# A hybrid encoder step on eight cores: the first pair's key products are made input tile by input tile, between the value products

### Which function is being tuned?

```python
h = rmsnorm(x, g_mix_pre)
qkvu = jnp.einsum("btd,de->bte", h, w_in)     # 1024 -> 4 x 512
q, k, v = (heads of 64) ; u = qkvu[..., 3 * D_ATTN:]
attn, pool, state = mixer(q, k, v, u)         # band attention (bias, softmax) | trailing means and maps
x = x + rmsnorm(jnp.einsum("bte,ed->btd", jnp.concatenate([attn, pool], -1), w_out), g_mix_post)
hf = jnp.einsum("btd,df->btf", rmsnorm(x, g_ff_pre), w_ff1)
x = x + rmsnorm(jnp.einsum("btf,fd->btd", jnp.square(jax.nn.relu(hf)), w_ff2), g_ff_post)
ple = jax.nn.sigmoid(x @ w_ple_gate) * (p @ w_ple)
x = x + rmsnorm(ple, g_ple_post)
```

### What does the change do?

The first pair's key weights leave the ring for a place of their own (`k0_raw`, `k0_hi`, `k0_lo`) and are loaded and split in three parts, of 1, 3 and 4 input tiles. TensorE makes each input tile's key products right after its value products, into columns 0 to 335 of banks 6 and 7. The sums of squares over partitions go to three pieces: bank 5 from column 128, and what banks 6 and 7 have free behind column 336. As the first key tile no longer counts in the ring, every later weight tile up to the output weights has another slot, and other earlier users to wait for; SyncE's order of loads is the same but for where it stops between the early loads.

```diff
@@ -74,9 +74,13 @@
 POST = (G_MIX_POST, G_FF_POST, G_PLE_POST)
 
 FIRST_TILES = 2
+SPLIT_AT = (0, 1, 3)
 FIRST_X = C_KEYS + FIRST_TILES * P
 
 WARM_UP = 9
+
+KEY_PARTS = ((0, 1), (1, 4), (4, 8))
+SUM_PARTS = ((0, 346, 5, 128), (346, 522, 6, HALF_KEYS), (522, XC, 7, HALF_KEYS))
 
 PIECES = ((0, 1), (1, 2), (2, 4), (4, 6), (6, 8))
 
@@ -90,7 +94,7 @@
 
 
 def slots_before(r):
-    return sum(2 if t in SPLIT else 1 for t in range(r))
+    return sum(2 if t in SPLIT else 1 for t in range(r) if t != W_K0)
 
 
 def slot_of(r):
@@ -99,13 +103,13 @@
 
 def arrivals(r):
 
-    return len([t for t in range(r + 1) if slot_of(t) == slot_of(r)])
+    return len([t for t in range(r + 1) if t != W_K0 and slot_of(t) == slot_of(r)])
 
 
 def last_user(r):
 
     mine = {slot_of(r)} | ({slot_of(r) + 1} if r in SPLIT else set())
-    return max(t for t in range(r) if mine & ({slot_of(t)} | ({slot_of(t) + 1} if t in SPLIT else set())))
+    return max(t for t in range(r) if t != W_K0 and mine & ({slot_of(t)} | ({slot_of(t) + 1} if t in SPLIT else set())))
 
 
 def build(nc, x_t, p_t, w_stream, vecs, w_pool, state_t, inv_n, bias_p, bias_s_in, cache_k, cache_v,
@@ -171,6 +175,9 @@
     prob = [late(f"prob{s}", [KEYS]) for s in range(2)]
     xg_own = at("xg_own", [KT, U_COLS], ("late", o))
     v_raw = [at(f"v_raw{i}", [KT * P], ("late", o + 4 * KT * U_COLS + i * SLOT)) for i in range(W_K0 - W_V)]
+    k0_at = o + 4 * KT * U_COLS + (W_K0 - W_V) * SLOT
+    k0_raw, k0_hi = at("k0_raw", [KT, P], ("late", k0_at)), at("k0_hi", [KT, P], ("late", k0_at + SLOT), F32R)
+    k0_lo = at("k0_lo", [KT, P], ("late", k0_at), F32R)
     pt = late("pt", [KEY_TILES, 2, P])
     kt = at("kt", [PAIRS, ALL_KEYS], ("keys", 0))
     x_sqr = [at(f"x_sqr{s}", [XC], ("q", s * XCB)) for s in range(2)]
@@ -250,6 +257,7 @@
         k_out, v_out, u_out, y_out = sem("k_out"), sem("v_out"), sem("u_out"), sem("y_out")
         const_made, qs_zero, bias_s_zero = sem("const_made"), sem("qs_zero"), sem("bias_s_zero")
         wv_first_high = sem("wv_first_high")
+        k0_in, k0_high, k0_low = [sem(f"k0_in{i}") for i in range(len(KEY_PARTS))], sem("k0_high"), sem("k0_low")
         wv_high, wv_low, wk_high, wk_low, w_used = sem("wv_high"), sem("wv_low"), sem("wk_high"), sem("wk_low"), sem("w_used")
         x_high, x_low, x_first_low, x_sq, ss_sum = sem("x_high"), sem("x_low"), sem("x_first_low"), sem("x_sq"), sem("ss_sum")
         own_gained, sample_gained = sem("own_gained"), sem("sample_gained")
@@ -342,6 +350,10 @@
             def load_x(k):
                 sp.dma_start(x_raw[:, k, :], x_t[:, k, :]).then_inc(x_in[k], 16)
 
+            def load_keys(i):
+                lo, hi = KEY_PARTS[i]
+                sp.dma_start(k0_raw[:, lo:hi, :], w_stream[W_K0, :, lo * P:hi * P].rearrange("p (k n) -> p k n", n=P)).then_inc(k0_in[i], 16)
+
             def load_bias(h):
                 if h >= 2:
                     sp.wait_ge(s_max, h - 1)
@@ -356,16 +368,20 @@
             sp.dma_start(v_raw[0][:, 0:D_ATTN], w_stream[W_V, :, 0:D_ATTN]).then_inc(first_half_in, 16)
             sp.dma_start(x_raw[:, 0, 0:FIRST_X], x_t[:, 0, 0:FIRST_X]).then_inc(first_x_in, 16)
             sp.dma_start(x_raw[:, 0, FIRST_X:XC], x_t[:, 0, FIRST_X:XC]).then_inc(x_in[0], 16)
+            load_keys(0)
             load_x(1)
             sp.dma_start(v_raw[0][:, D_ATTN:2 * D_ATTN], w_stream[W_V, :, D_ATTN:2 * D_ATTN]).then_inc(raw_in[0], 16)
+            load_keys(1)
             for i in range(1, 4):
                 load(i)
                 load_x(2 * i)
                 load_x(2 * i + 1)
+                if i == 1:
+                    load_keys(2)
             load_bias(0)
             load_bias(1)
             sp.dma_start(xa[:, :, :], x_t[:, :, C_OWN:C_OWN + OWN]).then_inc(xa_in, 16)
-            for r in range(W_K0, W_Q + 3):
+            for r in range(W_Q, W_U + 2):
                 load(r)
 
             sp.wait_ge(x_low, KT)
@@ -382,7 +398,7 @@
 
             sp.wait_ge(in_mm, 1)
             sp.dma_start(p_own[:, :, :], p_t).then_inc(p_in, 16)
-            for r in range(W_Q + 3, W_K1):
+            for r in range(W_U + 2, W_K1):
                 load(r)
             sp.wait_ge(v_put, 1)
             sp.dma_start(v_new, v_all[:, 0, :]).then_inc(v_out, 16)
@@ -438,6 +454,15 @@
             def token_tile(t):
                 return slice(C_KEYS + P * t, C_KEYS + P * (t + 1))
 
+            def first_keys(k):
+
+                pe.wait_ge(k0_low, 1 + [lo <= k < hi for lo, hi in KEY_PARTS].index(True))
+                for c in range(2):
+                    col = slice(C_KEYS + c * HALF_KEYS, C_KEYS + (c + 1) * HALF_KEYS)
+                    mm = mm3(ps[:, 6 + c, 0:HALF_KEYS], k0_hi[:, k, :], k0_lo[:, k, :], xs[:, k, 0, col], xs[:, k, 1, col], k == 0, k == KT - 1)
+                    if k == KT - 1:
+                        mm.then_inc(w_used if c else k_mm, 1)
+
             def sample_values(ks):
 
                 pe.wait_ge(sample_gained, ks[-1] + 1)
@@ -457,8 +482,8 @@
                 if k == KT - 1:
 
                     pe.wait_ge(ss_sum, KT)
-                    for i in range(2):
-                        mm = pe.matmul(ps[:, 6 + i, 0:XC // 2], ones[:, :], ss[:, i * XC // 2:(i + 1) * XC // 2], start=True, stop=True)
+                    for lo, hi, bank, c in SUM_PARTS:
+                        mm = pe.matmul(ps[:, bank, c:c + hi - lo], ones[:, :], ss[:, lo:hi], start=(bank == 5), stop=True, skip_group_check=True)
                     mm.then_inc(in_mm, 1)
                 s = slot_of(W_V + k // 2)
                 half = slice(D_ATTN * (k % 2), D_ATTN * (k % 2 + 1))
@@ -491,9 +516,11 @@
                     if last:
                         mm.then_inc(v_mm, 1)
                 if last:
+                    pe.wait_ge(in_root, len(SUM_PARTS))
                     mm = sample_values(range(KT))
                 if k % 2:
                     mm.then_inc(w_used, 1)
+                first_keys(k)
 
             def keys(j, quarter):
 
@@ -501,12 +528,9 @@
                 s = slot_of(k_tile(j))
                 hi, lo = by_k(w_part[s + 1]), by_k(w_part[s])
                 if quarter == 0:
-                    pe.wait_ge(wk_low, j + 1)
+                    pe.wait_ge(wk_low, j)
                 if half == 0:
-                    if j == 0:
-                        pe.wait_ge(in_root, 2)
-                    else:
-                        pe.wait_ge(k_t, 2 * (j - 1) + c + 1)
+                    pe.wait_ge(k_t, 2 * (j - 1) + c + 1)
                 col = slice(C_KEYS + c * HALF_KEYS, C_KEYS + (c + 1) * HALF_KEYS)
                 for k in range(4 * half, 4 * half + 4):
                     mm = mm3(ps[:, 6 + c, 0:HALF_KEYS], hi[:, k, :], lo[:, k, :], xs[:, k, 0, col], xs[:, k, 1, col], k == 0, k == KT - 1)
@@ -519,9 +543,6 @@
                 for k in range(KT):
                     mm = pe.matmul(out, w[:, k, :], xg_own[:, k, col], start=(k == 0), stop=(k == KT - 1))
                 mm.then_inc(w_used, 1)
-
-            for quarter in range(4):
-                keys(0, quarter)
 
             pe.wait_ge(own_gained, KT)
             pe.wait_ge(v_put, 2)
@@ -826,6 +847,11 @@
                 times(xs[:, k, 0, lo:XC], x_raw[:, k, lo:XC], vec[:, G_PRE, k:k + 1]).then_inc(x_high, 1)
                 if k == 1:
                     split_values()
+                if k in SPLIT_AT:
+                    i = SPLIT_AT.index(k)
+                    lo, hi = KEY_PARTS[i]
+                    act.wait_ge(k0_in[i], 16)
+                    copy(k0_hi[:, lo:hi, :], k0_raw[:, lo:hi, :]).then_inc(k0_high, 1)
 
                 if k >= 2:
                     act.wait_ge(ss_sum, k - 1)
@@ -836,11 +862,9 @@
                 act.wait_ge(raw_in[slot_of(r)], 16 * arrivals(r))
                 copy(w_part[slot_of(r) + 1][:, :], w_raw[slot_of(r)][:, :]).then_inc(wk_high, 1)
 
-            split_keys(0)
-
             act.wait_ge(in_mm, 1)
-            for i in range(2):
-                root(rb[:, i * XC // 2:(i + 1) * XC // 2], ps[:, 6 + i, 0:XC // 2]).then_inc(in_root, 1)
+            for lo, hi, bank, c in SUM_PARTS:
+                root(rb[:, lo:hi], ps[:, bank, c:c + hi - lo]).then_inc(in_root, 1)
 
             act.wait_ge(in_inv, 1)
             for t in range(KEY_TILES):
@@ -991,6 +1015,11 @@
                 gained_low(xs[:, k, 1, lo:XC], x_raw[:, k, lo:XC], vec[:, G_PRE, k:k + 1], xs[:, k, 0, lo:XC]).then_inc(x_low, 1)
                 if k:
                     split_values()
+                if k in SPLIT_AT:
+                    i = SPLIT_AT.index(k)
+                    lo, hi = KEY_PARTS[i]
+                    dve.wait_ge(k0_high, i + 1)
+                    sub(k0_lo[:, lo:hi, :], k0_raw[:, lo:hi, :], k0_hi[:, lo:hi, :]).then_inc(k0_low, 1)
                 if k:
                     dve.wait_ge(x_sq, k)
                     dve.wait_ge(ss_sum, k)
@@ -998,11 +1027,10 @@
 
             def split_keys(j):
                 s = slot_of(k_tile(j))
-                dve.wait_ge(wk_high, j + 1)
```

(4 more changed lines are left out.)

### What did one profiled run look like?

How to read it: one execution, slowest core, us unless ns; L and a number is a source line. 1 busy time by engine, 2 the same in 40 slices (tenths; PEclk the granted TensorE clock), 3 DMA queues, 4 the chain that set the end, 5 groups by cost and what they waited for, 6 DMA issues and landing times.

```text
span 264.9 us, 4846 instructions; the slowest of 8 cores (263.2 to 264.9 us)
## 1 busy us (share of the span) xinstructions
PE 256.4 (97%) x2097; PEld 242.0 (91%) x2097; DVE 81.5 (31%) x178; ACT 65.9 (25%) x127; POOL 27.1 (10%) x44
## 2 busy tenths in 40 slices
PE   8799999999999999999999999999999999999992
PEld 7578879999989988999999999999999999998981
DVE  2579762015543525029024011110000000206154
ACT  3598162013333353422102111110000000004141
POOL 2164000002900000201700000000000000001000
PEclk9999999999999999999999999999999999999998
DMA  6999599767453819999999999999999997000002
GB/s 133 248 317 296 217 293 309 262 235 217 131 174 110 238 37 288 291 316 352 327 338 344 263 314 334 342 337 320 355 273 296 350 325 277 4 0 2 0 0 82
DMA packets 21812, 61.87 MB, mean 234 GB/s; under 512 B 4096, under 2 KB 6400, under 8 KB 21536
## 3 DMA queue, kind: packets, MB, share of 16 engines
q1 hardware_dynamic: 21504, 61.41, 73.6%
q10 hardware_dynamic: 288, 0.16, 0.2%
HBM read 60.30 MB, written 1.26 MB: 232 GB/s over the span
## 4 chain that ended last, share of the span: by engine, by line
PE 90%; DMA 4%; DVE 1%; ACT 1%; SPq 1%; POOL 1%; issue 0%; POOLq 0%; DVEq 0%; ACTq 0%
PE ps L643 33%; PE ps L770 22%; PE ps L520 6%; DMA x_raw<-x_t 4%; PE ps L427 4%; PE ps L429 4%; PE ps L428 4%; PE ps L483 3%; PE ps L487 3%; PE ps L490 3%; PE ps L549 2%; PE ps L579 2%; PE ps L564 2%; PE ps L708 1%; PE ps L448 1%; DVE yg L962 1%
## 5 line engine op out<-in xcount | busy, mean ns | idle before, releaser
L643 PE MATMUL ps<-xg,w_raw 128*128 128x132 f32 x512 | 58.0, 276 | 0.2 <-DVE xg L962 0.2
L643 PEld LDWEIGHTS ps<-xg,w_raw 128*128 128x128 f32 x512 | 57.7, 190 | 0.4 <-DVE xg L962 0.4
L770 PE MATMUL ps<-hid,w_raw 128*128 128x132 f32 x512 | 57.8, 276 | 0.0
L770 PEld LDWEIGHTS ps<-hid,w_raw 128*128 128x128 f32 x512 | 57.7, 190 | 0.0
L427 PE MATMUL ps<-xs,w_part 128*128 128x336 f32 x64 | 21.2, 331 | 0.0
L429 PE MATMUL ps<-xs,w_part 128*128 128x336 f32 x64 | 20.3, 317 | 0.0
L428 PE MATMUL ps<-xs,w_part 128*128 128x336 f32 x64 | 20.2, 316 | 0.0
L909 ACT ACTIVATE sq<-ps 128x396 f32<-128x396 f32 (+1 forms) x8 | 3.1, 391 | 61.3 <-PE ps L770 55.4
L1155 DVE SCALAR_TENSOR_TENSOR hr<-ps,rf 128x264 f32<-128x264 f32 x16 | 6.7, 431 | 35.5 <-PE ps L643 35.3
L520 PE MATMUL ps<-xg_own,w_raw 128*128 128x132 f32 (+1 forms) x128 | 16.3, 289 | 0.0
L520 PEld LDWEIGHTS ps<-xg_own,w_raw 128*128 128x128 f32 x128 | 16.2, 190 | 0.0
(11 more groups left out here) (139 smaller groups left out, 279.0 us busy)
## 6 DMA issues: line engine op xcount, KB each, us to landing
w_raw<-w_stream SPq DMA_DIRECT2D x94, 512.0 KB, 16.7
bias<-bias_p SPq DMA_DIRECT2D x8, 320.0 KB, 3.6
x_raw<-x_t SPq DMA_DIRECT2D x7, 346.0 KB, 11.0
v_raw<-w_stream SPq DMA_DIRECT2D x3, 512.0 KB, 10.3
kc<-cache_k SPq DMA_DIRECT2D x1, 1024.0 KB, 8.6
vc<-cache_v SPq DMA_DIRECT2D x1, 1024.0 KB, 11.8
xa<-x_t SPq DMA_DIRECT2D x1, 528.0 KB, 15.9
v_raw<-w_stream SPq DMA_DIRECT2D x2, 256.0 KB, 5.6
```

The source lines that it names most:

```text
L643: mm = pe.matmul(out, w[:, k, :], right(k), start=(first and k == ks[0]), stop=(last and k == ks[-1]), skip_group_check=shared)
L770: mm = pe.matmul(out_at(1, m), w[:, k, :], hid[:, f, :], start=(f == 0), stop=(f == FT - 1))
```

### What were the times without the change?

| | |
|---|---|
| time, median of 3 runs (lowest, highest) | 266.93 us (266.52, 268.35) |
| profiled execution: its time, the slowest core's span | 266.94 us, 264.9 us |
| busy share of the span: TensorE, VectorE, ScalarE, GpSimd | 97%, 31%, 25%, 10% |
| TensorE's share of the chain that ended last | 90% |
| TensorE's waits in the first 60 us | 1.6 us for the high part of a value weight, 1.0 us for the ones, 0.3 us for the high part of an input tile |
| first pair's key products on TensorE | 39.32 to 46.82 us |
| data moved in slices 1 to 6 (6.6 us each) | 133, 248, 317, 296, 217, 293 GB/s |
| granted clock of the cores | 0.996 to 1.0 |

### What happened to the run time?

New time over old: 1.0365, so slower.

| | before | changed |
|---|---|---|
| median of 6 runs (lowest, highest) | 266.58 us (266.44, 268.35) | 276.91 us (275.21, 277.85) |
| ratio to before, 95% interval | | 1.0365 (1.0322 to 1.0407) |
| profiled execution: time, slowest span | 266.94 us, 264.9 us | 277.15 us, 275.0 us |

What follows compares the result with a forecast made beforehand. The prediction took the kernel as TensorE-bound (97% busy), with only the value stage's gaps to fill. A 0.8 us gain against 0.7 us of bias stall summed to -0.1 us: 266.8 us, range 265.6 to 268.4 us.

Steps and rivals of the forecast that it cites:

- The mechanism: SyncE's ordered queue: bias of heads 2 and 3 goes behind two loads (1 MB) and pool stores, issued near 73.7 us.
- The stall behind it: TensorE at the second pair's softmax: bias late by 1.6 us less 1.1 us slack, stalling 0.5 us, perhaps 1.3 us.
- the sum: Whole kernel: 0.8 us gained at the queries against 0.7 us lost, net -0.1 us, no change that shows.
- the way from the end of a pair's keys to its next bias table: Second pair: keys end about 71.5 us with the gain, bias issued near 73.7 us and landed near 78.3 us.
- some 270 GB/s: Second pair's bias: rate assumed between issue near 73.7 us and landing near 78.3 us.
- The early gain: Value stage: key products fill TensorE's gaps, less a later third input tile; net about 0.8 us at the queries.
- The later pairs lack the pool stores and should just fit in their slack: Bias tables of the pairs after the second: claimed to arrive within slack, with no stall added to the sum.
- The case named as the way to the slower side: Bias late for all three later pairs, 1.3 us each, giving 270.0 us; slower by over 1% had chance 0.08.
- 1.9 us of key products put into the gaps: Value stage: two input tiles' key shares, 0.94 us each, put in or ahead of TensorE's 1.60 and 0.32 us gaps.
- a third input tile that comes 1.1 us late: Value stage: 256 KB of key weights travel ahead of this tile, so it starts near 16.3 us, 1.1 us late.

### Why was the prediction wrong?

**The main cause.** The change slowed the kernel from 266.58 to 276.91 us because the softmax's bias tables arrive late. Taking the first key tile out of the weight ring moved the slots of the tiles up to the output weights, so that the first six output weight tiles had to wait for the keys of the second, third and fourth head pair; in SyncE's one ordered queue the bias tables stand behind them. Both halves of this were shown by runs on a second chip, which grants less clock. With only the queue's order changed in the changed kernel, each pair's bias ahead of the waiting weights, the loss was gone: 281.75 us against 281.62 us for the kernel before on that chip (ratio 1.0023, 0.9974 to 1.0072). With only those waits put into the kernel before, it rose from 281.62 to 291.75 us, by 10.1 us; on the first chip the change cost 10.3 us.

**The mechanism was forecast, its size was not.** The prediction saw that the second pair's bias would be issued near 73.7 us instead of 67.26 us, behind two output weight tiles and the pool stores (measured: 74.39 us). The stall behind it was forecast as 0.5 us, "perhaps 1.3" (the sum then takes 0.7 us, which no row gives), and measured as 2.63 us on the slowest core and 1.25 to 2.67 us over all eight.

The term that was too small is the way from the end of a pair's keys to its next bias table. Both ends of the wait hang on those keys: they release the weights, and VectorE wants the table 5.2 us after them, with 1.1 us of slack behind it. So the table may come 6.3 us after the keys. The prediction gave it 6.8 us (71.5 to 78.3 us); it took 8.8 us on the slowest core (70.25 to 79.03 us), and the second table cost VectorE 0.2 us more: 8.8 + 0.2 - 6.3 = 2.7 us. The queue was held by the first pool store for 2.38 us (0.61 us before), but this is not the main part: with the stores moved out of the way (on the second chip) the table still took 8.4 us. From 71 to 79 us the core moved 1.73 MB at 216 GB/s, where some 270 GB/s were reckoned; the two weight tiles and one table are 1.38 MB, so other transfers had their share of the time too. The early gain, 2.1 us on this core where 0.8 us was forecast, moves the keys, the release and the want together: in the kernel before with only the waits added, which has no such gain, the table again took 8.8 us (74.53 to 83.31 us) and the stall was 2.43 us.

**The step that failed most: "The later pairs lack the pool stores and should just fit in their slack".** For the third pair they nearly do on four cores (waits of 0.17 to 0.50 us on cores 3, 4, 6 and 7); on the slowest core they don't. With the pool stores moved out of the way nothing was recovered (290.36 us, ratio 1.035), and with the second pair's bias on time and the later ones left behind their weights the kernel was still at a ratio of 1.0289 (1.0211 to 1.0368), with stalls of 1.62 and 3.43 us on the slowest core. In the kernel before, 5.15 us lie between the end of a pair's keys, which now releases the weights (83.57 us for the third pair), and VectorE's want of the next table (88.72 us), and some 1.1 us of slack behind it: 6.3 us. From the issue of the weights to the work on the table it took 7.8 us in the run with only the second pair on time (85.79 to 93.57 us; stall 1.62 us) and 8.9 us in the changed kernel (86.07 to 94.94 us; stall 2.74 us). The prediction named no time for these transfers. The two weight tiles and one table, 1344 KB, would fit at its 270 GB/s (5.1 us, an estimate from these two numbers); from 86 to 95 us the slowest core moved 198 GB/s. In the changed kernel the three stalls are 2.63, 2.74 and 3.40 us, together 8.77 us. The case named as the way to the slower side, bias late for all three pairs, was the right one; its price of 1.3 us a pair should have been 2.6 to 3.4 us.

**A term that the sum lacked: the clock.** After the first and the last of its three stalls the slowest core ran for a while at about half its clock: 0.58 and 0.57 granted from 82 to 86 us, down towards 1.2 GHz, after a stretch with 0.12 us of work in 2 us. The page "TensorE: Matmul & The Clock Gate" of the Trainium skill, section "Part 1: The HAM clock gate (the "warmup" mystery)", says that throttled is the default state and activity releases it; the trace agrees in that the clock fell behind idle stretches, though not behind each. Between two turns of probabilities 4.00 us went by, not 2.40 us: 1.6 us for this one stall. Behind the last stall 112 to 118 us show 0.50 to 0.89, and from the sample products' start to the last output products it took 9.27 us (111.62 to 120.89 us), before 7.78 us (102.92 to 110.70 us): 1.5 us more. Behind the second stall, 2.74 us long, the clock stayed at 1.00 and nothing was lost. From the first query product to the last output products the slowest core took 12.3 us longer: 8.8 us of stalls, 3.1 us of clock, and 0.4 us for the most part of how a stall is counted (the listed idle time starts at the modelled end of a product; from start to start the three stalls are 9.2 us). Less 2.1 us of gain that is the 10.1 us between the spans, to 0.1 us.

**Which core counts.** In the profiled run cores 3, 4 and 7 ended at 265.1 to 265.5 us, within 2 us of before; cores 1 and 5 at 275.0 and 274.1 us. The time is that of the slowest. In all six runs each pair of neighbouring cores had one that ended 5.6 to 9.4 us before the other. Core 3 got 399 GB/s for its loads of the third pair while core 2, which reached them later, moved 29 GB/s; cores 0 and 1 fetched theirs together, at 263 and 243 GB/s from 90 to 92 us. That neighbours take the rate from each other is the likely reason, but no run changed that alone, so it is not shown. In either case one mean rate doesn't forecast the core that ends last.

**The gain: near in size on the mean, wrong on the core it was read from.** 0.8 us were forecast: 1.9 us of key products put into the gaps, less a third input tile that comes 1.1 us late. On the slowest core the third tile came at 15.06 us, before at 15.23 us, so the whole 1.9 us were had, and 2.1 us at the queries. Over all eight cores the third tile starts at 15.53 us in the mean, before at 14.18 us, 1.35 us late, and the queries 0.5 us earlier (45.36 against 45.89 us); on another chip they start 0.9 us earlier (46.05 against 46.94 us). The gaps before differ from core to core, 0.6 to 1.9 us, and the profile page shows the core with the longest. That 0.8 us lies between these numbers is in part luck. Switching between value and key products cost nothing to be seen: an input tile now takes 4.41 us on the slowest core (19.47 to 23.88 us) and took 3.47 us (18.80 to 22.27 us), and the difference is the 0.94 us of its key products.

### What carries over to other kernels?

When a buffer ring is renumbered, list for every later load which user it now waits for, and then what stands behind it in the same queue: a load that may wait belongs behind every load whose consumer comes sooner. Here three pairs of small tables behind waiting weights cost 3.65%. Price a late transfer with the bytes queued ahead of it, at the rate of the worst core while its neighbour fetches too, and allow for a halved clock behind a stall: here it came behind some stalls and not behind others.

### What did the runs show of the hardware?

- The rate at which a core fetched the same weights and tables lay between 243 and 399 GB/s over stretches of 2 us, highest where its neighbour moved 29 GB/s. The ends of the cores, 1.7 us apart before, were 9.9 us apart after the change.
- The length of a stall did not decide whether the clock fell. Some 4 us at 0.56 to 0.59 followed one of 2.63 us on core 1 and one of 1.86 us on core 0. None followed one of 2.74 us on core 1, one of 2.21 us on core 2 (the granted clock stayed at 1.00 from 82 to 86 us) and one of 1.73 us on core 3.
- Chips differ in the clock that they grant to one kernel. The feed-forward's first stage (384 records from the fifth tile on) took 43.20 us on every core of the first chip and 48.3 to 52.0 us on the other two; this is a stretch of it on core 0, the kernel before on the first chip, and the one with all bias tables issued first on the second:

```profile
137.00:179.00 42.00, 42.00 (x376) 42.00 (x375) 7.05 (x16) 6.17 (x15) 0.00 (x0) 1.00 1.00 323
```

```profile
142.00:190.00 48.00, 48.00 (x374) 48.00 (x373) 6.82 (x16) 6.18 (x15) 0.00 (x0) 0.86 1.00 328
```

The clock granted is 1.00 there and 0.86 here, at the same rate of transfer (323 and 328 GB/s). Beside such differences a gain below 1 us could not be followed to the end.
